# Feed-forward stage: chunk heads reordered on VectorE, and positive part and square of the halved chunks' rows made by ScalarE

## The diff under test

Five things change in the feed-forward part. ScalarE makes the first four gained blocks (NORMED) ahead of the norm's root. VectorE norms them first, interleaves token sums with the first down additions, and makes the low token parts ahead of the second plain chunk. The first weight sums and both low parts (EL) move; the second EL of each halved chunk is made inside the first panel's additions, and ScalarE splits the second up panel behind its first copy. In the halved chunks the positive part and the square are made by ScalarE, in two passes, in front of the high part, and VectorE's pass is gone. For the second layer's norm ScalarE squares all eight blocks into a tile of their own, and VectorE adds them as a tree.

```diff
             def all_gained(name, ready, panel_behind, squares_behind=0):
...
+                for k in range(KD):
+                    nc.scalar.activation(SQUARES[:, k, :], X[:, k, :], ACT.Square).then_inc(S["norm_sq"], 1)
+                gained_tokens(1, range(4))
                 root(name, D_MODEL, None, cols=True)
...
                         if c == 0 and f == 1:
-                            gained_tokens()
+                            gained_tokens(L, range(4, KD))
...
                 def high_of_chunk(i):
...
                     high_sums(i, 1)
-                    split_in(i, 4, n0 + 4 * PLAIN + 1)
...
                         hi(TG[:, u, 0:256], B[b0][:, 0:256]).then_inc(S["up_copied"], 1)
+                        if u == 0:
+                            split_in(i, 4, n0 + 4 * PLAIN + 1)
...
                             if f == 1:
                                 split_in(i, 4, n0 + 4 * PLAIN + 2 + u)
                             act.wait_ge(S["mlp_relu"], i * 4 + (4 * CHUNKS * L + 4 * PLAIN + 2 * u + f + 1))
-                            hi(HIDH[:, 2 * u + f, :], T[:, 2 * u + f, :]).then_inc(S["mlp_hid_hi"], 1)
+                            t = T[:, 2 * u + f, :]
+                            nc.scalar.activation(t, t, ACT.Relu)
+                            act.drain()
+                            nc.scalar.activation(t, t, ACT.Square)
+                            act.drain()
+                            hi(HIDH[:, 2 * u + f, :], t).then_inc(S["mlp_hid_hi"], 1)
...
                     added(second, b0 + 1, first).then_inc(free[b0 + 1], 1)
+                    if u == 0:
+                        low_sums(i, 1)
                     ve.drain()
...
                     added(near[:, 0:256], b0 + 1, third).then_inc(free[b0 + 1], 1)
-                    ve.drain()
-                    v.scalar_tensor_tensor(near, near, 0.0, near, ALU.max, ALU.mult).then_inc(S["mlp_relu"], 1)
+                    ve.drain().then_inc(S["mlp_relu"], 1)
                     ve.wait_ge(panel_used, i * 4 + (n0 + 4 * PLAIN + u + 1))
                     added(far[:, 256:512], b0 + 2, second).then_inc(free[b0 + 2], 1)
-                    ve.drain()
-                    v.scalar_tensor_tensor(far, far, 0.0, far, ALU.max, ALU.mult).then_inc(S["mlp_relu"], 1)
+                    ve.drain().then_inc(S["mlp_relu"], 1)
                     low_hidden(i * 4 + 4 * PLAIN, u)
...
                 plain_up(0, 0)
                 plain_up(0, 1)
-                ve.wait_ge(S["up_parts_hi"], PARTS_HI * L + 1)
+                normed()
                 down(0, 0)
-                normed()
-                down(0, 4)
-                sums_of_tokens()
+                sums_of_tokens_and_down()
+                down(0, 6, tiles=2)
+                low_tokens()
                 plain_up(1, 0)
-                low_tokens()
                 plain_up(1, 1)
-                sums_of_w(0, 0)
                 low_normed()
+                low_sums(0, 0)
                 down(1, 0)
-                low_sums(0, 0)
                 sums_of_w(0, 1)
                 down(1, 4)
                 with ve.Fori(0, HALVES - 1) as i:
-                    low_sums(i, 1)
                     halved_up(i, 0)
...
-            for k in range(KD - SQUARES_BEHIND, KD):
-                square_added("mlp1", k)
+            ve.wait_ge(S["norm_sq"], KD * FULL.index("mlp1") + 4)
+            v.tensor_tensor(SQUARES[:, 0:2, :], SQUARES[:, 0:2, :], SQUARES[:, 2:4, :], ALU.add)
...
+            v.tensor_tensor(SS[:, :], SQUARES[:, 0, :], SQUARES[:, 1, :], ALU.add).then_inc(S["norm_added"], KD - 1)
```

More of the change, by code:

```diff
@@ L25 @@
 PARTS_SPLIT = 2 + 2 * HALVES
-PARTS_HI = PARTS_SPLIT + 1
+PARTS_HI = PARTS_SPLIT + 2
 DILATIONS = (1, 4, 16)
@@ L234, in program @@
                 NORMED = sb("NORMED", [128, KD, 512], f32, c2)
+            with ExitStack() as c2:
+                SQUARES = sb("SQUARES", [128, KD, 512], f32, c2)
             TOKB = sb("TOKB", [128, 4, 4, 2, 256], f32r, c)
@@ L1278, in gained, with gained_tokens @@
                 square(name, k)
+            def gained_tokens(L, rows):
+                for k in rows:
+                    nc.scalar.activation(NORMED[:, k, :], X[:, k, :], ACT.Copy, scale=gain(f"mlp{L}", k))
+                act.drain().then_inc(S["up_parts_hi"], 1)
             def all_gained(name, ready, panel_behind, squares_behind=0):
@@ L1284, in all_gained @@
                         square(name, k)
-                for k in range(KD - squares_behind, KD):
-                    square(name, k)
                 if name != "mlp1":
+                    for k in range(KD - squares_behind, KD):
+                        square(name, k)
                     root(name, D_MODEL, RS)
                     return
+                for k in range(KD):
+                    nc.scalar.activation(SQUARES[:, k, :], X[:, k, :], ACT.Square).then_inc(S["norm_sq"], 1)
+                gained_tokens(1, range(4))
                 root(name, D_MODEL, None, cols=True)
@@ L1711, in high_sums @@
                     act.wait_ge(S["up_parts_f32"], i * 2 + (PARTS_SPLIT * L + 3 + u))
-                    if u == 0:
-                        act.wait_ge(S["up_parts_split"], i * 2 + (PARTS_SPLIT * L + 2))
                     hi(EH[:, u, :, :], SUMS[:, :, :]).then_inc(S["up_parts_hi"], 1)
@@ L1762, in _ @@
                     gained("mlp0", k, mixed_x(k), N_MLP0 + 1)
+            gained_tokens(0, range(4))
             root("mlp0", D_MODEL, RS)
@@ L2427, in plain_up, with low_hidden @@
                         ve.drain().then_inc(free[f], 1)
-                    low_hidden(c * 4, j)
-                def low_hidden(before, j):
-                    for f in range(2 * j, 2 * j + 2):
+                    if c < PLAIN - 1 or j == 0:
+                        low_hidden(c * 4, j)
+                        return
+                    low_hidden(c * 4, j, (2,))
+                    sums_of_w(0, 0, lambda: low_hidden(c * 4, j, (3,)))
+                def low_hidden(before, j, tiles=None):
+                    for f in tiles or range(2 * j, 2 * j + 2):
                         ve.wait_ge(S["mlp_hid_hi"], before + (at + f + 1))
@@ L2436, in normed @@
                     for k in range(0, KD, 2):
+                        ve.wait_ge(S["up_parts_hi"], PARTS_HI * L + 1 + k // 4)
                         end = v.tensor_tensor(NORMED[:, k:k + 2, :], NORMED[:, k:k + 2, :],
@@ L2440, in normed, with sums_of_tokens_and_down @@
                     ve.drain()
-                def sums_of_tokens():
+                def sums_of_tokens_and_down():
                     b11, b12, b21, b22 = (NORMED[:, k:k + 4, t:t + 256] for k in (0, 4) for t in (0, 256))
@@ L2445, in sums_of_tokens @@
                     v.tensor_tensor(TOK[:, 2], b22, b12, ALU.subtract)
+                    down(0, 4, tiles=1)
                     ve.drain()
                     v.tensor_tensor(TOK[:, 1], b22, TOK[:, 0], ALU.subtract)
+                    down(0, 5, tiles=1)
                     ve.drain()
@@ L2452, in low_tokens @@
                 def low_tokens():
-                    ve.wait_ge(S["up_parts_hi"], PARTS_HI * L + 2)
+                    ve.wait_ge(S["up_parts_hi"], PARTS_HI * L + 3)
                     lo(TOKL[:, :, :, :], TOK[:, :, :, :], TOKH[:, :, :, :]).then_inc(S["up_parts_split"], 1)
                 def low_normed():
-                    ve.wait_ge(S["up_parts_hi"], PARTS_HI * L + 3)
+                    ve.wait_ge(S["up_parts_hi"], PARTS_HI * L + 4)
                     lo(HL[:, 0:4, 0:256], NORMED[:, 0:4, 0:256], HH[:, 0:4, 0:256])
@@ L2460, in low_normed, with sums_of_w @@
                     ve.drain().then_inc(S["up_parts_split"], 1)
-                def sums_of_w(i, u):
+                def sums_of_w(i, u, between=None):
                     slot, first = (n0 + u) % 2, n0 + 4 * PLAIN + u
@@ L2469, in sums_of_w @@
                     v.tensor_tensor(SUMS[:, 0], a21, a22, ALU.add)
+                    if between is not None:
+                        between()
                     ve.drain()
@@ L2476, in low_sums @@
                 def low_sums(i, u):
-                    ve.wait_ge(S["up_parts_hi"], i * 2 + (PARTS_HI * L + 4 + u))
+                    ve.wait_ge(S["up_parts_hi"], i * 2 + (PARTS_HI * L + 5 + u))
                     lo(EL[:, u, :, :], SUMS[:, :, :], EH[:, u, :, :]).then_inc(S["up_parts_split"], 1)
@@ L2506, in halved_up, with down @@
                     added(near[:, 0:256], b0 + 1, third).then_inc(free[b0 + 1], 1)
-                    ve.drain()
-                    v.scalar_tensor_tensor(near, near, 0.0, near, ALU.max, ALU.mult).then_inc(S["mlp_relu"], 1)
+                    ve.drain().then_inc(S["mlp_relu"], 1)
                     ve.wait_ge(panel_used, i * 4 + (n0 + 4 * PLAIN + u + 1))
                     added(far[:, 256:512], b0 + 2, second).then_inc(free[b0 + 2], 1)
-                    ve.drain()
-                    v.scalar_tensor_tensor(far, far, 0.0, far, ALU.max, ALU.mult).then_inc(S["mlp_relu"], 1)
```

(17 more changed lines are left out.)

## What the kernel has to compute

```python
for layer in range(DEPTH):
    y = _rms_norm(h, mix_norm_g[layer])
    ...
    h = h + y
    y = _rms_norm(h, mlp_norm_g[layer])
    h = h + jnp.square(jax.nn.relu(y @ w_up[layer])) @ w_down[layer]
return _rms_norm(h, final_norm_g)
```

## Where the time went without the edit

| | |
|---|---|
| time, median of 3 | 2153.93 us (2153.61 to 2155.35) |
| profiled execution | 2153.67 us, span 2151.6 us |
| TensorE busy | 2115.6 us (98%) |
| VectorE busy | 1495.2 us (69%) |
| ScalarE busy | 931.0 us (43%) |
| GpSimd busy | 1012.7 us (47%) |
| chain that ended last | PE 77%, DVE 11%, DVEq 3%, ACT 3%, issue 3% |
| granted TensorE clock, mean | 0.995 |

### Profiler output for the unedited kernel

How to read it: one execution, slowest core, us unless ns; L and a number is a source line. 1 busy time by engine, 2 the same in 40 slices (tenths; PEclk the granted TensorE clock), 3 DMA queues, 4 the chain that set the end, 5 groups by cost and what they waited for, 6 DMA issues and landing times.

```text
span 2151.6 us, 30946 instructions
## 1 busy us (share of the span) xinstructions
PE 2115.6 (98%) x10510; PEld 1771.6 (82%) x10510; DVE 1495.2 (69%) x2145; ACT 931.0 (43%) x1367; POOL 1012.7 (47%) x707
## 2 busy tenths in 40 slices
PE   9999999999999999999999999999999999999998
PEld 7888888778888888877888878888788887878886
DVE  7655556887777777778355788887565565788885
ACT  5433233555655555555435433334345445333333
POOL 4443535355444344425535655554443324655553
PEclk9999999999999999999999999999999999999998
DMA  6222222232222222223222222224221211223221
GB/s 225 88 103 84 97 82 79 89 137 98 79 78 78 78 86 89 92 95 109 103 76 86 98 98 97 97 97 137 98 70 69 79 60 64 93 98 103 107 103 58
DMA packets 38423, 202.16 MB, mean 94 GB/s; under 512 B 4396, under 2 KB 9644, under 8 KB 16077
## 3 DMA queue, kind: packets, MB, share of 16 engines
q1 hardware_dynamic: 29504, 191.46, 25.4%
q10 hardware_dynamic: 8844, 9.70, 1.6%
HBM read 195.90 MB, written 5.24 MB: 93 GB/s over the span
## 4 chain that ended last, share of the span: by engine, by line
PE 77%; DVE 11%; DVEq 3%; ACT 3%; issue 3%; POOL 1%; DMA 1%; ACTq 0%; SPq 0%; POOLq 0%
PE bank L466 13%; PE bank L467 12%; PE bank L472 12%; PE bank L453 9%; PE bank L454 9%; PE bank L455 9%; PE bank L945 4%; PE bank L951 2%; DVE SUMS L1915 1%; ACT WH L1195 1%; POOL WL L384 1%; PE bank L1039 1%; DVEq L2494 1%; DVE X L2138 1%; PE bank L748 1%
## 5 line engine op out<-in xcount | busy, mean ns | idle before, releaser
L384 POOL TENSOR_TENSOR WL<-RAW,WH 128x512 fp32r<-128x512 f32 x700 | 1006.5, 1468 | 1109.6 <-ACT WH L1195 1109.6
L1195 ACT ACTIVATE WH<-RAW 128x2048 fp32r<-128x2048 f32 (+1 forms) x190 | 336.2, 1773 | 217.3 <-PE bank L472 113.8
L466 PE MATMUL bank<-HB,WH 128*128 128x512 f32 x776 | 308.3, 397 | 0.8 <-DVEq L2580 0.8
L467 PE MATMUL bank<-HB,WH 128*128 128x512 f32 x776 | 302.9, 390 | 0.0
L472 PE MATMUL bank<-HB,WL 128*128 128x512 f32 x776 | 194.4, 393 | 0.0
L466 PEld LDWEIGHTS bank<-HB,WH 128*128 128x128 f32 x776 | 146.0, 188 | 32.6 <-DVEq L2580 1.0
L472 PEld LDWEIGHTS bank<-HB,WL 128*128 128x128 f32 x776 | 145.7, 188 | 32.4 <-issue 2.4
L467 PEld LDWEIGHTS bank<-HB,WH 128*128 128x128 f32 x776 | 146.0, 188 | 30.3 <-issue 1.0
L1195 ACT ACTIVATE EH<-SUMS 128x1536 fp32r<-128x1536 f32 x24 | 35.7, 1489 | 180.1 <-DVEq L2474 165.0
L453 PE MATMUL bank<-HIDH,WH 128*128 128x512 f32 x256 | 99.9, 390 | 1.1 <-DVE HIDL L1891 1.0
L454 PE MATMUL bank<-HIDL,WH 128*128 128x512 f32 x256 | 99.7, 389 | 0.0
(11 more groups left out here) (476 smaller groups left out, 5079.1 us busy)
## 6 DMA issues: line engine op xcount, KB each, us to landing
RAW<-panels SPq DMA_DIRECT2D x174, 1024.0 KB, 4.8
X<-xin SPq DMA_DIRECT2D x4, 512.0 KB, 7.8
xsave<-X ACTq DMA_DIRECT2D x4, 512.0 KB, 2.8
X<-xsave ACTq DMA_DIRECT2D x1, 2048.0 KB, 11.7
TAB<-scratch ACTq DMA_DIRECT2D x16, 128.0 KB, 3.2
out<-ACC SPq DMA_DIRECT2D x8, 256.0 KB, 2.3
RAW<-panels SPq DMA_DIRECT2D x2, 512.0 KB, 6.7
T<-xtok SPq DMA_DIRECT2D x2, 512.0 KB, 12.4
```

Of the source, the lines that this page charges most:

```text
L384: gp.tensor_tensor(WL[:, s, cs], RAW[:, s, cs], WH[:, s, cs].bitcast(f32), ALU.subtract).then_inc(lo_ready, 1)
L466: nc.tensor.matmul(o, wh[:, columns[k - k0]], xh[:, k, :], start=first and k == k0, stop=False)
L467: nc.tensor.matmul(o, wh[:, columns[k - k0]], xl[:, k, :], start=False, stop=False)
L1195: return nc.scalar.activation(dst, src, ACT.Copy)
```

## Expected

TensorE was taken to bound the feed-forward stages nearly everywhere, so gains come only where it waits. 2153.9 + 24 (second panel) + 4 (next chunk) - 9 (heads and norm) = 2173 us; predicted 2172, range 2150 to 2188.

## Measured

Change in run time: +1.4%.

The changed kernel took 2186.02 us (median of 4, 2183.85 to 2186.63) against 2154.64 us for the kernel before in the same comparison: a ratio of 1.0142, 95% interval 1.0129 to 1.0155, so about 31 us slower (32 to 33 us against the other measurements of the kernel before, 2153.4 to 2153.9 us). The profiled execution has a span of 2183.4 us.

The account below looks back on a forecast made before the run.

Parts of the forecast that it names:

- The step on the second panel: Halved chunks, second up panel: far tile's high part about 2.0 us later, VectorE's additions and TensorE too; 24 us over twelve.
- The step on the carried delay: Delay behind the second panel pushes VectorE's work into the next chunk: up to 1 us in ten chunks, counted as 4.
- The gain at the heads: Before each layer's first halved chunk: moved work removes 3.9 us waits, 7.8 us; shorter sum of squares 1 to 2; about 9.
- The strongest way to the other side: Halved chunks: relieved VectorE catches up before TensorE needs the sums; head's gain left, about 2145 us; chance of faster 0.13.

## Review

### Why the direction was right and the size too small

**Main cause.** The change made the kernel 31 us slower because ScalarE's two added passes per tile put off the far tile's high part, for which VectorE stands still before it may add the next panel's products, and TensorE waits for those additions. With the passes alone on the kernel before, the time was 2182.6 us against 2153.4; with the passes alone taken out of the changed kernel it was 2154.6. With all passes kept and only ScalarE's weight split moved behind the far tile it was 2159.2, so most of the loss comes from what stands in front of the far tile on ScalarE and not from the amount of its work; ScalarE is busy 18.86 of 44.80 us. A second cause acts only together with the passes: with the low part of the second weight sums put back to its old place, the passes kept, the time was 2172.8, 13.2 us less.

The Trainium skill says the same of the queues: "ScalarE/VectorE/GpSimdE queues are strict FIFO" (PSUM — Partial Sum Buffer, Engine vs sequencer instructions). The trace agrees: VectorE stood idle 3.03 us in front of the far tile's low part, and the first addition of the next panel, whose copied operand was there at 2049.56, began at 2050.55 behind it.

**The step on the second panel held.** The prediction put the far tile's high part 2.0 us later and TensorE with it, 24 us in twelve chunks. TensorE's wait there grew from 0.28 to 2.04 us in a steady chunk, 1.76 each or 21 us. The estimate came from adding the rows of passes on one engine in program order, and from a row that said that the chain had no slack.

**The step on the carried delay was sized too small.** This was the largest error. The prediction counted 4 us for what the delay behind the second panel costs in the next chunk. TensorE waited 1.23 us in the first panel of a steady chunk; summed over the twelve chunks of the timeline, 15.8 us. Two things make it: the delay itself, 0.43 us per chunk when the passes were alone, and the second low part of the weight sums, which the change set between the additions of this panel. The prediction had no term for that move. Putting that pass back took 13.2 us off the changed kernel. At its new place it also took 2.64 us and not 1.75. VectorE's timelines show it, of before and then of the changed kernel, and GpSimd's of the changed kernel:

```profile
1971.67 1.75 DVE L1891 TENSOR_TENSOR EL<-SUMS,EH 128x1536 fp32r<-128x1536 f32 x1
```

```profile
2037.47 2.64 DVE L1901 TENSOR_TENSOR EL<-SUMS,EH 128x1536 fp32r<-128x1536 f32 x1
2037.20 6.54 POOL L386 TENSOR_TENSOR WL<-RAW,WH 128x512 fp32r<-128x512 f32 x4 [5.10 <-ACT WH L1197]
```

The 1.75 us slot of before lay in front of the first addition, where TensorE did not yet wait. The length at the new place hangs on a race: in the changed kernel the pass began 0.27 us after GpSimd's work. With the passes given back to VectorE it stands at the same place but begins 0.10 us before GpSimd, and takes 1.75 us, as VectorE's and GpSimd's timelines of that kernel show:

```profile
1970.62 1.75 DVE L1896 TENSOR_TENSOR EL<-SUMS,EH 128x1536 fp32r<-128x1536 f32 x1
1970.72 6.55 POOL L386 TENSOR_TENSOR WL<-RAW,WH 128x512 fp32r<-128x512 f32 x4 [5.51 <-ACT WH L1197]
```

With one pass left out, and with the split behind the far tile, it also began first (by about 0.1 us), took 1.75 us, and TensorE's wait in the first panel stayed under 0.25 us.

**The gain at the heads was sized too large.** A head is the stretch in front of a layer's first halved chunk. The prediction counted 9 us: 7.8 for the wait of 3.9 us on TensorE's products at each head, 4.1 us on its weight loads, and 1 to 2 for the second layer's norm. The 4.1 us waits did go, and with them 1.9 us of waits for low parts in the second layer's first plain chunk; the wait at the norm fell by only 0.4 us (1.9 to 1.5). But a kernel in which the steady chunks wait as little as before, with one pass left out, was 6.0 us faster, not 9. The second layer's head has a new wait. TensorE's weight loads and, below, VectorE's additions to X there, from the two engines' timelines:

```profile
1852.59 0.29 PEld L455 LDWEIGHTS bank<-HB,WH 128*128 128x128 f32 x1 [3.47 <-issue]
```

```profile
1850.70 1.23 DVE L2463 TENSOR_TENSOR TOK<-NORMED,TOK 128x1024 f32<-128x1024 f32 x1
1851.84 0.68 DVE L2538 TENSOR_TENSOR X<-X,bank 128x512 f32<-128x512 f32 x1
```

The addition to X ends at 1852.52 and frees a bank, and 0.07 us later TensorE begins the next plain chunk. Norming and token sums were put in front of these additions, so the banks came free late. The profile names no releaser for this wait; that it is the bank is read from the times and the program, no run tested it. In the first halved chunk of each layer about 1.6 us of waiting is left as well, behind the moved low part.

**A cost that the prediction did not see.** Behind the first layer's feed-forward part ScalarE issues 16 table loads for the attention. Before, the issue began at 1475.93, under ScalarE's last passes. In the changed kernel's ScalarE timeline it begins only with the last pass, behind the drains in front of that pass, and the next weight split stands behind it:

```profile
1491.67 0.63 ACT L1197 ACTIVATE HIDH<-T 128x512 fp32r<-128x512 f32 x1
1491.70 9.46 ACTq L1692 DMA_DIRECT2D TAB<-scratch  x16
1501.26 1.92 ACT L1197 ACTIVATE WH<-RAW 128x2048 fp32r<-128x2048 f32 x1 [8.95 <-issue]
```

Before, that split waited for TensorE and not for the issue. TensorE's waits behind it (1500 to 1524 us) sum to 4.9 us against 0.7 before, about 4 us once. With the passes given back to VectorE the issue again began early, at 1474.97, and these waits fell to 1.0 us. That the drains hold the issue back is read from the order of these rows; no run took the drains away alone.

**The sum as measured.** 21 for the second panel, 16 for the first, 4 for the table loads, and less 6 for the rest of the change, as the kernel with one pass left out has it. That 6 already holds 3 us of first-panel waits in the first chunks and 1 us behind the table loads, which must not be counted twice: 21 + 16 + 4 - 6 - 3 - 1 = 31 us, against 31.4 to 32.6 measured, by the measurement of the kernel before that is taken. The prediction's terms were 24, 4, nothing and less 9, a sum of 19; the measured time lies 2 us under the upper end of its range.

**The strongest way to the other side** was that VectorE, relieved of its passes, would catch up. It was busy 2.9 us less per period and waited more: in front of the second panel's additions ScalarE's high part of the far tile, and the copy behind it, held it up. With only one pass per tile on ScalarE the delay was absorbed: the period was 41.70 us against 41.75 before, and the head's gain was left, 6.0 us. So that way exists, at half the dose.

### What to carry to other kernels

When work moves from a busy engine to an idle one, count its time not against the idle engine's free share but along the path of the result: what stands in front of it in that engine's order, and what the waiting engine has queued behind that wait. VectorE at 72% and ScalarE at 42% of a period did hold TensorE up. If a pass must move, look for long work in front of it that nobody needs soon: here moving a 1.90 us weight split from in front of the far tile to behind it gave back 27 us. And a wait that is absorbed today has a size: a delay of 0.7 us cost nothing here, 1.4 us more cost 3.2 us per chunk (41.70 to 44.86 us), in part because it let GpSimd begin ahead of a VectorE pass. Two engines' instructions that begin 0.1 to 0.3 us apart are worth a look: which of them comes first can change with any move.

### What the runs showed of the hardware

How long a VectorE pass with two inputs from on-chip memory takes depends on which of VectorE and GpSimd begins first. The pass of 128x512 values took 0.69 us with GpSimd idle and 1.29 to 1.45 when it was issued while GpSimd was subtracting weights. The pass of 128x1536 values took 1.75 us when it began 0.10 us before GpSimd's subtractions and 2.64 us when it began 0.27 us after the first of them. In both cases one of GpSimd's four subtractions took 2.81 us, where the middle one of the four took 1.29: the two engines hold each other up. With the passes given back, GpSimd's instructions ended at 1977.27 and the pass that was issued at 1976.40 ended at 1977.82: it was held up until GpSimd was done, and ended 0.55 us behind it. So moving GpSimd's work within the chunk changed the time of VectorE's passes, and in that kernel the chunk was 0.7 us longer; that the one made the other is read from the timeline and not tested.

The Trainium skill has the rule (SBUF — State Buffer, Who interferes with whom): a VectorE instruction with two inputs there contends with a GpSimd instruction that reads there, and the one that is issued later blocks. The times above agree.

A step that depends on the one before it costs ScalarE 0.70 us with its drain (2043.54 to 2044.24 and on to 2044.94 for 128x512 values in the changed kernel), although an independent pass behind another begins 0.54 us after it (2044.94 to 2045.48).
